# An expert pass written once, with short skips by class, in a loop without the hint for its branch back

## The chip, the cores and the metric

One NeuronCore of a Trainium2 chip runs the kernel. The metric is the device time of one execution in microseconds (us); lower is better.

## The reference

A trunk of two layers in float32 on 256 tokens of width 1024: an even layer (two kinds of attention, then a dense SwiGLU) and an odd one (convolution and chunked attention, then a mixture of eight experts), with a last RMSNorm. The change lies in the mixture of experts alone:

```python
logits = (t @ w_router).astype(jnp.float32)
top_vals, top_idx = lax.top_k(logits, TOP_K)            # 2 of 8 experts
gates = jax.nn.softmax(top_vals, axis=-1)
combine = jnp.sum(jax.nn.one_hot(top_idx, N_EXPERTS) * gates[..., None], axis=1)
for e in range(N_EXPERTS):                              # d_ff of an expert: 3584
    out = out + combine[:, e:e + 1] * swiglu(t, w_gate[e], w_up[e], w_down[e])
```

## The kernel before

**Two-part numbers.** Every weight is split into a high part (fp32r) and the remainder. ScalarE copies `raw` to `whi` (`hi`, L500), VectorE subtracts to get `wlo` (`lo`, L785), and TensorE adds up products of high and low parts. Weights come in units of 1 MB, which SyncE loads into a ring of six `raw` buffers as VectorE sets them free; `whi` and `wlo` are rings of three. ScalarE's cast of unit u + 3 waits until TensorE has finished unit u (`pe_half`), VectorE waits for the cast (`hi_done`), and TensorE waits for `lo_done`.

**A pass.** An expert has JOB = 42 units: 28 for gate and up (seven chunks of four: q = 0, 1 gate, q = 2, 3 up) and 14 for down. The tokens of an expert are gathered into up to two tiles of 128 rows. How full they are makes the expert's class, which VectorE computes before the loop from the counts: class 0 has up to 64 tokens, class 1 up to 128, class 2 up to 192, class 3 more. A half-filled tile is "folded": its low parts stand in the rows' other half, so it takes two products per cell instead of three (`products`, L1596, matmuls L1598, L1600, L1601), but its gate values need one matmul more (`fold_gate`, L1639) before ScalarE's Silu. ScalarE's work in a chunk of class 0: at q = 1 it copies the raw gate (L726), at q = 2 it runs Silu on the folded sum (L741), after q = 1 it copies the turned activations of the chunk before (`ea_hi`, L746), and in each unit it casts (L500). A whole tile has its Silu at q = 1 (L728). VectorE multiplies with the up part at q = 3 (L1145). TensorE turns a chunk (`turn_chunk`, L1658 and L1660), gathers the next expert's tokens in the down phase, and scatters the last expert's output after unit 1 (L1678, L1679).

**Control flow.** TensorE, ScalarE and VectorE each run `each_expert` (L477): a loop over seven experts whose branch back carries a prefetch hint, and then the eighth expert written out. In each, `by_class` (L457) branches on the class that was loaded from `cls_i`, and the whole pass is written four times, once for each class, in the order 3, 2, 1, 0. Each engine's instructions stand in one stream, and a pass goes straight through its body. The order of the work on each engine is the order in which the body is written. ScalarE's function-table loads are not in the source: the compiler places them.

```python
            with eng.If(cls > 0):
                with eng.If(cls > 1):
                    with eng.If(cls > 2):
                        body(3)
```

Of the kernel before, what the change touches and what calls it, by code (L numbers as in the profile page):

```python
# [118 lines left out]
def trunk(nc, w, out):  # L119

    ctx = ExitStack()
    with ctx:
# [105 lines left out]
        with ExitStack() as moe:  # L228
            with ExitStack() as tmp:
# [12 lines left out]
                sel = sb("sel", [P, T, N_EXP], F32, tmp)  # L242
                h_all = sb("h_all", [P, T, D], F32, tmp)
# [22 lines left out]
            over_f = sb("over_f", [P, 4, N_EXP], F32, moe)  # L266
            cls_i = sb("cls_i", [P, N_EXP], I32, moe)
# [182 lines left out]
        def tiles_of(cls):  # L450
            return range(1 if cls < 2 else 2)

        def folded(cls):

            return {0: 0, 2: 1}.get(cls)

        def by_class(eng, cls, body):  # L457

            with eng.If(cls > 0):
                with eng.If(cls > 1):  # L460
                    with eng.If(cls > 2):
                        body(3)
                    with eng.Else():
                        body(2)
                with eng.Else():
                    body(1)
            with eng.Else():
                body(0)

        def class_of(eng, e):  # L470
            return eng.value_load(cls_i[0:1, bass.ds(e, 1)], min_val=0, max_val=3)

# [12 lines left out]
        def _(act):  # L485
# [230 lines left out]
            def step(j, u, cls, last):  # L716

                c, q = u // 4, u % 4
                up_to = folded(cls)
                if u < 4 * EC and q == 1:  # L720
# [8 lines left out]
                    if up_to is None:  # L729
                        ins.then_inc(S["e_silu"], 2)  # L730
                if u == JOB - 1:
                    act.wait_ge(pe_half, gm(j, JOB))
                    for t in tiles_of(cls):
                        for h in range(2):
                            act.copy(y_hi[t][:, h * C:(h + 1) * C],
                                     ps[:, Y_BANK[t][h], :]).then_inc(S["y_hi_s"], 1 if cls > 1 else 2)
# [5 lines left out]
                if u % 4 == 1 and 4 < u <= 4 * EC + 1:  # L742
                    act.wait_ge(S["e_tr"], 2 * EC * j + 2 * c)
                    b0 = 0 if c == EC else 4
                    for t in tiles_of(cls):
                        ins = act.copy(ea_hi[:, 4 * c - 4:4 * c, t * P:(t + 1) * P],  # L746
                                       ps[:, b0 + t, :].rearrange("p (k s) -> p k s", k=4))
                    ins.then_inc(S["e_hi"], 1)
# [10 lines left out]
            def expert(j, last):  # L759
                cls = class_of(act, j)  # L760

                def body(cls):
                    for u in range(JOB):
                        step(j, u, cls, last)

                by_class(act, cls, body)
# [6 lines left out]
        def _(dve):  # L773
# [344 lines left out]
            dve.tensor_tensor(over_f[:, 3, :], over_f[:, 3, :], over_f[:, 2, :], ALU.add)  # L1118
# [19 lines left out]
            def step(j, u, cls, last):  # L1138

                c, q = u // 4, u % 4  # L1140
                if u < 4 * EC and q == 3:
                    dve.wait_ge(pe_half, gm(j, u + 1))
                    dve.wait_ge(S["e_silu"], 2 * EC * j + (2 * c + 2))
                    for t in tiles_of(cls):
                        ins = dve.tensor_tensor(e_a[:, t, :], ps[:, 2 + t, :], e_a[:, t, :], ALU.mult)  # L1145
                    ins.then_inc(S["e_ufree"], 1)
                if u == JOB - 1:
                    for t in tiles_of(cls):
                        for h in range(2):
                            dve.wait_ge(S["y_hi_s"], 4 * j + ((2 * t + h + 1) if cls > 1 else 2 * (h + 1)))  # L1150
                            hs = slice(h * C, (h + 1) * C)
                            ins = dve.tensor_tensor(y_lo[t][:, hs], ps[:, Y_BANK[t][h], :],
                                                    y_hi[t][:, hs].bitcast(F32), ALU.subtract)
                    ins.then_inc(S["y_lo_s"], 1)
                if not last or u + RING < JOB:
                    lo(gm(j, u + RING), (G_MOE + u + RING) % RAW)
                if u % 4 == 1 and 4 < u <= 4 * EC + 1:
                    dve.wait_ge(S["e_hi"], EC * j + c)
                    b0 = 0 if c == EC else 4
                    blk = slice(4 * c - 4, 4 * c)  # L1160
                    for t in tiles_of(cls):
                        turned = ps[:, b0 + t, :].rearrange("p (k s) -> p k s", k=4)
                        if t == folded(cls):
                            own = ea_hi[:, blk, t * P + H:(t + 1) * P]
                            ins = dve.tensor_tensor(own, turned[:, :, H:P], own.bitcast(F32), ALU.subtract)
                        else:
                            tt = slice(t * P, (t + 1) * P)
                            ins = dve.tensor_tensor(ea_lo[:, blk, tt], turned, ea_hi[:, blk, tt].bitcast(F32), ALU.subtract)
                    ins.then_inc(S["e_lo"], 1)
# [35 lines left out]
            def expert(j, last):  # L1205
                cls = class_of(dve, j)

                def body(cls):
                    for u in range(JOB):
                        step(j, u, cls, last)  # L1210

                by_class(dve, cls, body)
# [27 lines left out]
        def _(pe):  # L1240
# [355 lines left out]
            def products(dst, a_hi, a_lo, b_hi, b_lo, start, stop, own_low):  # L1596

                pe.matmul(dst, a_hi, b_hi, start=start, stop=False)  # L1598
                if not own_low:
                    pe.matmul(dst, a_lo, b_hi, start=False, stop=False)  # L1600
                return pe.matmul(dst, a_hi, b_lo, start=False, stop=stop)  # L1601

            def unit(j, u, cls):
                g, r = gm(j, u), (G_MOE + u) % RING
                if u < 4 * EC:
# [7 lines left out]
                    pe.wait_ge(lo_done, g + 1)  # L1613
                    bh, bl = cols_view(whi[:, r, :], 4), cols_view(wlo[:, r, :], 4)
                    for t in tiles_of(cls):
                        rs = slice(t * P, (t + 1) * P)
                        for k in range(4):
                            kk = u % 2 * 4 + k
                            last = products(ps[:, 2 * up + t, :], g_hi[:, kk, rs], g_lo[:, kk, rs], bh[:, k, :], bl[:, k, :],
                                            kk == 0, kk == KD - 1, t == folded(cls))  # L1620
                else:
# [5 lines left out]
                    pe.wait_ge(lo_done, g + 1)  # L1627
                    bh, bl = cols_view(whi[:, r, :], 2), cols_view(wlo[:, r, :], 2)
                    for t in tiles_of(cls):
# [107 lines left out]
```

## Time and profile before

| | us |
|---|---|
| timed runs, median of 3 | 1746.75 (1744.51 to 1749.02) |
| the profiled execution | 1743.84 |
| its span, first to last instruction | 1742.0 |
| TensorE matmuls busy | 1599.1 (92%) |
| VectorE busy | 1179.6 (68%) |
| ScalarE busy | 1036.6 (60%) |

The mean granted TensorE clock was 0.958 of full speed. In the profile PE is TensorE, PEld its weight loads, DVE VectorE, ACT ScalarE, and a q behind an engine's name is its sequencer. Matmuls are pipelined and their ends are modelled, so busy TensorE is not TensorE at its peak. A row of the windows gives a stretch, its length, the busy time (and x instructions) of PE, PEld, DVE, ACT and POOL, then the granted clock, the busy share of the DMA engines and GB/s. The eight passes of the experts fill the stretch from 528.6 to 1727.9 us. Idle time of an engine off the critical path costs nothing in itself.

### The profile page before, as it was taken

What the parts mean: (1) busy time and instruction counts of PE and PEld (TensorE: products, weight loads), DVE (VectorE), ACT (ScalarE), POOL (GpSimd) and SP (SyncE); (2) the same over time, 40 slices, a digit from 0 to 9 for tenths busy, and PEclk for the clock granted to TensorE, in tenths of its full rate; (3) what the DMA queues carried; (4) which work ended last, traced back from release to release, by engine and by line L of the source; (5) the groups of instructions that cost most, each with busy time, mean ns of one, the idle gap of its engine ahead of it and who ended that gap; (6) DMA issues with size and microseconds to landing.
All of it is one profiled execution on the core that took longest, in us unless ns stands there. A gap on an engine that the chain in (4) does not pass through costs nothing.

```text
span 1742.0 us, 20204 instructions
## 1 busy us (share of the span) xinstructions
PE 1599.1 (92%) x7183; PEld 1260.9 (72%) x7184; DVE 1179.6 (68%) x969; ACT 1036.6 (60%) x958; POOL 29.1 (2%) x35
## 2 busy tenths in 40 slices
PE   8989999999798989998979999969999699998896
PEld 6767888877576678776758888858888577767664
DVE  4534545458976978877975555445554499999797
ACT  5455543348347876776864444434454478888685
POOL 0000000006000000000000000000000000000000
PEclk9968999999889999999989999989999899999899
DMA  9501555534056998997994555536555499999995
GB/s 339 188 31 49 193 192 171 186 115 160 1 206 220 387 397 299 361 322 284 389 386 151 203 202 199 198 130 202 194 198 205 155 344 396 390 390 403 324 390 221
DMA packets 184400, 425.47 MB, mean 244 GB/s; under 512 B 8196, under 2 KB 11444, under 8 KB 184278
## 3 DMA queue, kind: packets, MB, share of 16 engines
q1 hardware_dynamic: 184278, 423.86, 67.8%
q8 instruction: 75, 1.23, 0.3%
q14 instruction: 47, 0.39, 0.1%
HBM read 422.77 MB, written 1.06 MB: 243 GB/s over the span
## 4 chain that ended last, share of the span: by engine, by line
PE 68%; issue 11%; DVE 9%; ACT 7%; DMA 4%; DVEq 1%; SPq 0%; ACTq 0%
PE ps L1598 16%; PE ps L1601 15%; PE ps L1600 7%; PE ps L1245 6%; PE ps L1243 6%; PE ps L1244 6%; DVE wlo L785 6%; ACT whi L500 4%; DMA raw<-in_od_exp_gate_dram 2%; PE ps L1658 2%; PE ps L1285 1%; DVE cv L1018 1%; DMA raw<-in_od_exp_down_dram 1%; PE ps L1678 1%; PE ps L1679 1%
## 5 line engine op out<-in xcount | busy, mean ns | idle before, releaser
L785 DVE TENSOR_TENSOR wlo<-raw,whi 128x2048 fp32r<-128x2048 f32 x399 | 909.5, 2291 | 451.4 <-ACT whi L500 447.0
L500 ACT CAST whi<-raw 128x2048 fp32r<-128x2048 f32 x399 | 762.7, 1913 | 466.3 <-PE ps L1601 295.4
L1598 PE MATMUL ps<-whi,g_hi 128*128 128x512 f32 x1120 | 481.7, 430 | 83.4 <-issue 58.7
L1601 PE MATMUL ps<-wlo,g_hi 128*128 128x512 f32 x1120 | 449.5, 401 | 0.0
L1598 PEld LDWEIGHTS ps<-whi,g_hi 128*128 128x128 f32 x1120 | 215.3, 192 | 159.8 <-issue 69.3
L1601 PEld LDWEIGHTS ps<-wlo,g_hi 128*128 128x128 f32 x1120 | 215.0, 192 | 58.7 <-issue 11.5
L1598 PE MATMUL ps<-whi,ea_hi 128*128 128x512 f32 x560 | 224.8, 401 | 5.8 <-ACT e_a L741 3.5
L1601 PE MATMUL ps<-wlo,ea_hi 128*128 128x512 f32 x560 | 221.1, 395 | 0.0
L1600 PE MATMUL ps<-whi,g_lo 128*128 128x512 f32 x336 | 134.9, 401 | 0.0
L1598 PEld LDWEIGHTS ps<-whi,ea_hi 128*128 128x128 f32 x560 | 105.2, 188 | 38.9 <-DVE wlo L785 10.0
L1601 PEld LDWEIGHTS ps<-wlo,ea_hi 128*128 128x128 f32 x560 | 105.3, 188 | 22.5
L1600 PEld LDWEIGHTS ps<-whi,g_lo 128*128 128x128 f32 x336 | 64.9, 193 | 17.3 <-issue 3.4
L1245 PE MATMUL ps<-whi,f_lo 128*128 128x512 f32 (+1 forms) x192 | 72.8, 379 | 0.0
L1243 PE MATMUL ps<-whi,f_hi 128*128 128x512 f32 (+1 forms) x192 | 72.3, 376 | 0.0
L1244 PE MATMUL ps<-wlo,f_hi 128*128 128x512 f32 (+1 forms) x192 | 72.1, 375 | 0.0
L1600 PE MATMUL ps<-whi,ea_lo 128*128 128x512 f32 x168 | 66.1, 393 | 0.0
L1145 DVE TENSOR_TENSOR e_a<-ps,e_a 128x512 f32<-128x512 f32 x70 | 46.8, 685 | 19.4 <-PE ps L1601 19.4
L1658 PEld LDWEIGHTS ps<-kept,e_a 128*128 128x128 f32 x392 | 50.3, 191 | 3.1
L1644 PE MATMUL ps<-e_raw,kept 128*128 128x512 f32 x98 | 50.4, 596 | 1.4 <-DVE x L1180 1.4
L1658 PE MATMUL ps<-kept,e_a 128*128 128x128 f32 x392 | 51.7, 275 | 0.0
L1243 PE MATMUL ps<-whi,e_hi 128*128 128x512 f32 x128 | 50.9, 398 | 0.0
L1245 PE MATMUL ps<-whi,e_lo 128*128 128x512 f32 x128 | 50.9, 398 | 0.0
(287 smaller groups left out, 1782.1 us busy)
## 6 DMA issues: line engine op xcount, KB each, us to landing
raw<-in_od_exp_gate_dram SPq DMA_DIRECT2D x112, 1024.0 KB, 6.3
raw<-in_od_exp_up_dram SPq DMA_DIRECT2D x112, 1024.0 KB, 6.2
raw<-in_od_exp_down_dram SPq DMA_DIRECT2D x112, 1024.0 KB, 7.8
raw<-in_ev_w_in_dram SPq DMA_DIRECT2D x12, 1024.0 KB, 11.4
raw<-in_ev_ffn_gate_dram SPq DMA_DIRECT2D x11, 1024.0 KB, 5.0
raw<-in_ev_ffn_up_dram SPq DMA_DIRECT2D x11, 1024.0 KB, 5.0
raw<-in_ev_ffn_down_dram SPq DMA_DIRECT2D x11, 1024.0 KB, 4.8
raw<-in_od_w_in_dram SPq DMA_DIRECT2D x10, 1024.0 KB, 5.1
```

The lines of the kernel that those rows point to most:

```text
L500: act.copy(whi[:, r, :], raw[:, s, :]).then_inc(hi_done, 1)
L785: dve.tensor_tensor(wlo[:, r, :], raw[:, s, :], whi[:, r, :].bitcast(F32), ALU.subtract).then_inc(lo_done, 1)
L1018: dve.scalar_tensor_tensor(out=cv[:, b, :], in0=uT[:, b, bass.ds(k, SEQ)], scalar=conv[:, b, bass.ds(k, 1)], in1=cv[:, b, :], op0=ALU.mult ...
L1145: ins = dve.tensor_tensor(e_a[:, t, :], ps[:, 2 + t, :], e_a[:, t, :], ALU.mult)
L1243: pe.matmul(dst, a_hi, b_hi, start=start, stop=False)
L1244: pe.matmul(dst, a_hi, b_lo, start=False, stop=False)
L1245: return pe.matmul(dst, a_lo, b_hi, start=False, stop=stop)
L1598: pe.matmul(dst, a_hi, b_hi, start=start, stop=False)
L1600: pe.matmul(dst, a_lo, b_hi, start=False, stop=False)
L1601: return pe.matmul(dst, a_hi, b_lo, start=False, stop=stop)
L1644: pe.matmul(ps[:, 6, :], kept[:, K_FOLD:K_FOLD + P], e_raw[:], start=True, stop=True).then_inc(S["e_tr"], 1)
L1658: last = pe.matmul(dst, block_in, kept[:, K_FOLD:K_FOLD + P], start=True, stop=True)
```

## The change

The four bodies become one. Inside it, what only some classes need stands under short conditions (class > 0, > 1, > 2), on TensorE in every unit, on ScalarE and VectorE where the tile's handling differs. A second table, `whole`, is computed beside the class (1 for classes 1 and 3) and loaded by TensorE and ScalarE with it; it skips the folded gate. TensorE's products are grouped by kind, and the first group waits for `hi_done` alone. Where there are two tiles, tile 1 comes before tile 0 in some steps. The loop loses the hint.

```diff
-            with nc.Fori(0, LAST, engines=[eng.engine], hint_back_edge=True) as j:
+            with nc.Fori(0, LAST, engines=[eng.engine]) as j:
```

ScalarE's step, its first and third parts:

```diff
                 if u < 4 * EC and q == 1:
-                    act.wait_ge(pe_half, gm(j, u + 1))
...
-                    for t in tiles_of(cls):
-                        if t == up_to:
-                            act.copy(e_raw[:], ps[:, t, :]).then_inc(S["e_silu"], 1)
-                        else:
-                            ins = act.activation(e_a[:, t, :], ps[:, t, :], ACT.Silu)
+                    with act.If(cls > 0):
+                        with act.If(cls > 1):
+                            gate_ready()
+                            act.activation(e_a[:, 0, :], ps[:, 0, :], ACT.Silu)
+                            with act.If(cls > 2):
+                                act.activation(e_a[:, 1, :], ps[:, 1, :], ACT.Silu).then_inc(S["e_silu"], 2)
+                            with act.Else():
+                                act.copy(e_raw[:], ps[:, 1, :]).then_inc(S["e_silu"], 1)
+                        with act.Else():
+                            gate_ready()
+                            act.activation(e_a[:, 0, :], ps[:, 0, :], ACT.Silu).then_inc(S["e_silu"], 2)
+                    with act.Else():
+                        gate_ready()
+                        act.copy(e_raw[:], ps[:, 0, :]).then_inc(S["e_silu"], 1)
...
-                if u < 4 * EC and q == 2 and up_to is not None:
-                    act.wait_ge(S["e_tr"], 2 * EC * j + (2 * c + 1))
-                    act.activation(e_a[:, up_to, :], ps[:, 6, :], ACT.Silu).then_inc(S["e_silu"], 1)
+                if u < 4 * EC and q == 2:
+                    with act.If(whole < 1):
+                        with act.If(cls > 1):
+                            act.wait_ge(S["e_tr"], 2 * EC * j + (2 * c + 1))
+                            act.activation(e_a[:, 1, :], ps[:, 6, :], ACT.Silu).then_inc(S["e_silu"], 1)
+                        with act.Else():
+                            act.wait_ge(S["e_tr"], 2 * EC * j + (2 * c + 1))
+                            act.activation(e_a[:, 0, :], ps[:, 6, :], ACT.Silu).then_inc(S["e_silu"], 1)
                 if u % 4 == 1 and 4 < u <= 4 * EC + 1:
+                    with act.If(cls > 1):
+                        act.wait_ge(S["e_tr"], 2 * EC * j + 2 * c)
+                        act.copy(ea_hi[:, 4 * c - 4:4 * c, P:SEQ], ps[:, b0 + 1, :].rearrange("p (k s) -> p k s", k=4))
```

TensorE's products of a unit (`cells(t)` gives the four cells of tile t):

```diff
+            def products(g, cls, cells):
+                pe.wait_ge(hi_done, g + 1)
+                for dst, a_hi, _, b_hi, _, first, _ in cells(0):
+                    pe.matmul(dst, a_hi, b_hi, start=first, stop=False)
+                with pe.If(cls > 0):
+                    for dst, _, a_lo, b_hi, _, _, _ in cells(0):
+                        pe.matmul(dst, a_lo, b_hi, start=False, stop=False)
+                    with pe.If(cls > 1):
...
+                        with pe.If(cls > 2):
...
+                        pe.wait_ge(lo_done, g + 1)
+                        for dst, a_hi, _, _, b_lo, _, final in cells(1):
+                            pe.matmul(dst, a_hi, b_lo, start=False, stop=final)
+                pe.wait_ge(lo_done, g + 1)
+                for dst, a_hi, _, _, b_lo, _, final in cells(0):
+                    last = pe.matmul(dst, a_hi, b_lo, start=False, stop=final)
+                last.then_inc(pe_half, 1)
```

The pass on TensorE (ScalarE's and VectorE's alike), and the second table on VectorE:

```diff
-                cls = class_of(pe, j)
-                def body(cls):
-                    for u in range(JOB):
-                        unit(j, u, cls)
...
-                by_class(pe, cls, body)
+                cls, whole = class_of(pe, j), whole_of(pe, j)
+                for u in range(JOB):
+                    unit(j, u, cls)
...
+            dve.tensor_tensor(over_f[:, 4, :], over_f[:, 0, :], over_f[:, 1, :], ALU.subtract)
+            dve.tensor_tensor(over_f[:, 4, :], over_f[:, 4, :], over_f[:, 2, :], ALU.add)
-            dve.tensor_copy(cls_i[:], over_f[:, 3, :])
+            dve.tensor_copy(cls_i[:], over_f[:, 3:5, :].rearrange("p n e -> p (n e)"))
```

VectorE's steps (the multiplication at q = 3, the low parts of `ea`, the low parts of the output) and TensorE's `turn_chunk` and `fold_gate` get conditions of the same kind.

## Rows read from the trace of the kernel before

**Rows 1.** The page: its head, and the chain that ended last, by engine

```profile
span 1742.0 us, 20204 instructions
...
PE 68%; issue 11%; DVE 9%; ACT 7%; DMA 4%; DVEq 1%; SPq 0%; ACTq 0%
```

**Rows 2.** Windows of passes 1, 4, 6: busy time by engine, clock, DMA

```profile
645.84:787.06 141.22, 133.94 (x605) 108.75 (x605) 108.25 (x68) 95.58 (x70) 0.00 (x0) 0.97 0.93 330
...
1147.75:1385.48 237.73, 224.29 (x1010) 180.72 (x1011) 118.12 (x84) 106.14 (x93) 0.00 (x0) 0.97 0.55 187
...
1497.10:1612.85 115.75, 104.83 (x478) 80.72 (x479) 110.49 (x72) 99.49 (x79) 0.00 (x0) 0.99 1.04 394
```

**Rows 3.** Timeline of PE: the first matmul of each pass, idle time before it

```profile
528.57 0.79 PE L1598 MATMUL ps<-whi,g_hi 128*128 128x512 f32 x1 [4.33 <-issue]
...
645.84 0.79 PE L1598 MATMUL ps<-whi,g_hi 128*128 128x512 f32 x1 [5.78 <-DVE wlo L785]
...
787.06 0.79 PE L1598 MATMUL ps<-whi,g_hi 128*128 128x512 f32 x1 [7.22 <-issue]
...
911.18 0.79 PE L1598 MATMUL ps<-whi,g_hi 128*128 128x512 f32 x1 [12.21 <-issue]
...
1147.75 0.79 PE L1598 MATMUL ps<-whi,g_hi 128*128 128x512 f32 x1 [13.37 <-issue]
...
1385.48 0.79 PE L1598 MATMUL ps<-whi,g_hi 128*128 128x512 f32 x1 [13.45 <-issue]
...
1497.10 0.50 PE L1598 MATMUL ps<-whi,g_hi 128*128 128x512 f32 x1 [0.20 <-DVE wlo L785]
...
1612.85 0.77 PE L1598 MATMUL ps<-whi,g_hi 128*128 128x512 f32 x1 [5.25 <-issue]
```

**Rows 4.** Branches on PE's sequencer by line: ns min/median/max, first and last start

```profile
L459 PEldq COMPARE_BRANCH  x8: 85/236/6295, 524.7 to 1606.4; - x8
...
L463 PEldq COMPARE_BRANCH  x2: 5286/5517/5748, 1130.0 to 1367.7; - x2
...
L479 PEldq COMPARE_BRANCH  x7: 97/5092/6257, 638.0 to 1605.6; - x7
...
L479 PEldq COMPARE_BRANCH  x1: 261/261/261, 1494.9 to 1494.9; - x1
```

**Rows 5.** Table loads on ACT by line: ns min/median/max, first and last start

```profile
L500 ACT ACT_TABLE_LOAD  x7: 1283/1283/1283, 528.2 to 1499.9; - x7
...
L741 ACT ACT_TABLE_LOAD  x4: 1283/1283/1283, 541.6 to 1508.9; - x4
...
L728 ACT ACT_TABLE_LOAD  x3: 1283/1283/1283, 654.3 to 1157.1; - x3
...
L709 ACT ACT_TABLE_LOAD  x1: 1283/1283/1283, 509.6 to 509.6; - x1
```

**Rows 6.** Timeline of ACT in a chunk of pass 6: start, length, idle before

```profile
1547.73 0.59 ACT L726 COPY e_raw<-ps 128x512 f32<-128x512 f32 x1 [0.98 <-PE ps L1658]
1548.21 1.91 ACT L500 CAST whi<-raw 128x2048 fp32r<-128x2048 f32 x1
1550.02 0.58 ACT L746 CAST ea_hi<-ps 128x512 fp32r<-128x512 f32 x1
1550.49 1.93 ACT L500 CAST whi<-raw 128x2048 fp32r<-128x2048 f32 x1
1552.31 0.60 ACT L741 ACTIVATE e_a<-ps 128x512 f32<-128x512 f32 x1
...
1558.10 0.58 ACT L726 COPY e_raw<-ps 128x512 f32<-128x512 f32 x1 [0.97 <-PE ps L1658]
```

**Rows 7.** Timeline of ACT: cast, table load and Silu in pass 5

```profile
1396.52 1.91 ACT L500 CAST whi<-raw 128x2048 fp32r<-128x2048 f32 x1 [3.14 <-PE ps L1601]
1398.45 1.28 ACT L741 ACT_TABLE_LOAD   x1
1399.74 0.60 ACT L741 ACTIVATE e_a<-ps 128x512 f32<-128x512 f32 x1
```

More of the change, by code:

```diff
@@ L448, in trunk, with whole_of @@
         H = P // 2
[L450 to L468, printed above, removed]
         def class_of(eng, e):
             return eng.value_load(cls_i[0:1, bass.ds(e, 1)], min_val=0, max_val=3)
+        def whole_of(eng, e):
+            return eng.value_load(cls_i[0:1, bass.ds(e + N_EXP, 1)], min_val=0, max_val=1)
         def is_(j, e):
@@ L731, in step @@
                 if u == JOB - 1:
+                    with act.If(cls > 1):
+                        act.wait_ge(pe_half, gm(j, JOB))
+                        for h in range(2):
+                            act.copy(y_hi[1][:, h * C:(h + 1) * C], ps[:, Y_BANK[1][h], :])
                     act.wait_ge(pe_half, gm(j, JOB))
[L733 to L736, printed above, removed]
+                    for h in range(2):
+                        act.copy(y_hi[0][:, h * C:(h + 1) * C], ps[:, Y_BANK[0][h], :]).then_inc(S["y_hi_s"], 1)
@@ L742, in step @@
                 if u % 4 == 1 and 4 < u <= 4 * EC + 1:
+                    b0 = 0 if c == EC else 4
+                    with act.If(cls > 1):
+                        act.wait_ge(S["e_tr"], 2 * EC * j + 2 * c)
+                        act.copy(ea_hi[:, 4 * c - 4:4 * c, P:SEQ], ps[:, b0 + 1, :].rearrange("p (k s) -> p k s", k=4))
                     act.wait_ge(S["e_tr"], 2 * EC * j + 2 * c)
[L744 to L747, printed above, removed]
@@ L748, in step @@
-                    ins.then_inc(S["e_hi"], 1)
+                    act.copy(ea_hi[:, 4 * c - 4:4 * c, 0:P],
+                             ps[:, b0, :].rearrange("p (k s) -> p k s", k=4)).then_inc(S["e_hi"], 1)
                 if u == 8:
@@ L1157, in step, with high_ready, all_low, own_low @@
                 if u % 4 == 1 and 4 < u <= 4 * EC + 1:
-                    dve.wait_ge(S["e_hi"], EC * j + c)
                     b0 = 0 if c == EC else 4
                     blk = slice(4 * c - 4, 4 * c)
[L1161 to L1169, printed above, removed]
+                    turned = [ps[:, b0 + t, :].rearrange("p (k s) -> p k s", k=4) for t in range(2)]
+                    def high_ready():
+                        dve.wait_ge(S["e_hi"], EC * j + c)
+                    def all_low(t):
+                        tt = slice(t * P, (t + 1) * P)
+                        return dve.tensor_tensor(ea_lo[:, blk, tt], turned[t], ea_hi[:, blk, tt].bitcast(F32), ALU.subtract)
+                    def own_low(t):
+                        own = ea_hi[:, blk, t * P + H:(t + 1) * P]
+                        return dve.tensor_tensor(own, turned[t][:, :, H:P], own.bitcast(F32), ALU.subtract)
+                    with dve.If(cls > 0):
+                        with dve.If(cls > 1):
+                            with dve.If(cls > 2):
+                                high_ready()
+                                all_low(1)
+                            with dve.Else():
+                                high_ready()
+                                own_low(1)
+                        high_ready()
+                        all_low(0).then_inc(S["e_lo"], 1)
+                    with dve.Else():
+                        high_ready()
+                        own_low(0).then_inc(S["e_lo"], 1)
                 if u == LEAD - 1:
@@ L1206, in expert @@
                 cls = class_of(dve, j)
[L1208 to L1212, printed above, removed]
+                for u in range(JOB):
+                    step(j, u, cls, last)
             each_expert(dve, expert)
@@ L1594, in gather @@
                 last.then_inc(S["ga_mm"], 1)
[L1596 to L1601, printed above, removed]
+            def products(g, cls, cells):
[6 more added lines that the diff above has]
+                    with pe.If(cls > 1):
+                        for dst, a_hi, _, b_hi, _, first, _ in cells(1):
+                            pe.matmul(dst, a_hi, b_hi, start=first, stop=False)
+                        with pe.If(cls > 2):
+                            for dst, _, a_lo, b_hi, _, _, _ in cells(1):
+                                pe.matmul(dst, a_lo, b_hi, start=False, stop=False)
+                        pe.wait_ge(lo_done, g + 1)
[5 more added lines that the diff above has]
+                last.then_inc(pe_half, 1)
             def unit(j, u, cls):
```

123 lines of the change are left out of this document (68 added, 55 removed).

## The prediction

> **What bounds the kernel now.** I read the page first: the span is 1742.0 us, and the chain that ended last is 68% TensorE and 11% "issue", time in which an engine waited for nothing that the profile shows [rows 1]. The profiled run took 1743.84 us, 1.8 us beside its span; the median of the three timed runs is 1746.75 us (1744.51 to 1749.02), 2.9 us above it. My sum is made against 1743.84 and moved by those 2.9 us at the end.
>
> Then the stretches, one per expert pass; one row of each kind stands in [rows 2]. By length and number of matmuls the eight passes are of three kinds: five of class 0 (passes 0, 2, 5, 6, 7; like pass 6, whose stretch has 478 matmuls in 115.75 us), one of class 1 (pass 1, 605 matmuls) and two of class 2 (passes 3 and 4, 1010 matmuls in some 237 us). The class 2 pass has TensorE busy for 224 of 237.7 us with the DMA engines at 0.55; the class 0 pass has the DMA engines at 1.04, with VectorE and ScalarE busy 95% and 86% of it.
>
> Third, the first matmul of each pass and TensorE's idle time before it [rows 3]. Seven of the eight passes start after 4.3 to 13.5 us of idle TensorE, 62 us in all, most of it "issue". Fourth, the branches by source line [rows 4]. On TensorE's sequencer a branch that falls through, or whose target is at hand, takes 0.09 to 0.26 us (the loop's branch back at 1494.9: 261 ns), but a far taken one takes 5.1 to 6.3 us: into a body (L459), over the bodies that follow (L463) or back to the loop's head (L479, median 5092 ns). The reader should see two things: each far branch costs about 5.3 us; and the branch back, which carries the hint, still costs 5.1 us in the median, although its target was named at the head of the pass.
>
> Fifth, ScalarE [rows 5 to 7]. A chunk of four gate and up units takes 10.37 us in class 0 (1547.73 to 1558.10) [rows 6]. ScalarE's function tables are loaded seven times at L500, at the head of each pass in the loop, and seven times before the first Silu of a pass (L741, L728) [rows 5]. In the steady chunk there is none: the Silu table also serves the copies.
>
> **The change, part by part.**
> *Boundaries between passes.* Before, a pass can cost TensorE three far branches; afterwards one per iteration, the branch back. The single body holds all products of class 3 (24 pairs of weight load and matmul for each of 42 units, 1008 pairs before the turns), more than any pass of before executes, so its head will not be at hand; I take 5.3 us, the level of L463's cheapest (5286 ns), for each of six taken ones. The hint's removal I cost at nothing, since hinted and unhinted far branches cost the same; bounds are 0 and 1 us each. TensorE's sequencer runs ahead of its engine: in pass 4, L463 began at 1367.7 while the last matmul ended at 1385.48 - 13.45 = 1372.0, a lead of 4.3 us; in pass 0 the branch back began at 638.0, the matmuls ended at 640.1, a lead of 2.0 us [rows 3, 4]. Loading the class and branching takes 0.8 us (1605.6 to 1606.4), and a second value load some 0.45 us more, so the first matmul comes 1.5 us after the branch. The gap is then 5.3 + 1.5 - 4.3 = 2.5 us after a class 1 or 2 pass, and 5.3 + 1.5 - 2.0, say 5.5 us with the fetch slowed beside transfers, after class 0. Against [rows 3]: into pass 0 4.33 to 1.0 (straight code): -3.3; pass 1 5.78 to 5.8: 0; pass 2 7.22 to 2.5: -4.7; pass 3 12.21 to 5.5: -6.7; passes 4 and 5 13.4 to 2.5: -10.9 each; pass 6 0.20 to 5.5: +5.3; pass 7 5.25 to 0.5 (straight on): -4.8. Sum -36. After a long gap the first matmuls run at the lower clock level (the first one of each such pass is 0.79 us, against 0.50 after the gap of 0.20); with shorter gaps some of that goes: -3. Together **-39 us**.
>
> *Table loads on ScalarE.* The kernel doesn't place these; the compiler does. The rows show its rule: the head of the loop is reached from the code before, with Exp's table (L709), and from the branch back, with Silu's. Both serve a copy, yet a load stands before the first cast of each looped pass; the last pass, after the loop, reached with Silu's table by every way, has none at L500 (x7 for 8 passes) or L741 [rows 5]. So where two ways with different tables meet, the compiler loads again. The change makes such joins inside the body. At q = 1 the arms of class 1 to 3 run Silu and the arm of class 0 only copies: join, and the next cast loads. At q = 2 the folded Silu stands under a condition: one load in it, and one at the cast after the join (q = 3), whichever class runs. That is 3 loads per chunk in class 0, none of them in the steady chunk of before. One costs 1.29 us (1398.45 to 1399.74), and the cast ahead is no longer overlapped (1.93 instead of 1.81): 1.41 us [rows 6, 7]. The Trainium skill, "ScalarE: Activation LUTs", section "What ACT_TABLE_LOAD costs", adds a drain of about 1.38 us to each switch; by it a chunk would be 3.8 us longer than below and the forecast some 1915 us. The rows show the 1.29 us, so I hold to them.
>
> ScalarE's work in a class 0 chunk, start to start [rows 6]: 4 casts at 1.81, the raw copy 0.48, the ea_hi copy 0.47, and 0.48 for the Silu, as for the copy of its size: 8.7 us of 10.37. With 3 x 1.41 it is 12.9 us. I followed the ring of three through such a chunk: each wait of ScalarE on TensorE (units of about 1.9 us) is met before ScalarE comes to it, and TensorE waits instead for the Silu and the casts. So ScalarE becomes the bound, +2.5 us for each of five full chunks and +1.7 us over the first and last (in the first, TensorE's scatter and a Silu load are there already): 14.4 us a pass, **+72 us** for five. Bounds: 11 us a pass, if idle time takes in a load, and 18 us, if each of seven chunks pays in full. In the down phase (14 units, copies alone) I expect the times of before, so nothing is given back there, and the transfers, at 1.04 before, simply get room. Pass 1 (class 1) has 3 loads a chunk also; its ScalarE was busy 95.6 of 141.2 us and comes to about the pace of TensorE: **+5** (0 to 12). Passes 3 and 4: 4 loads a chunk, 5.6 us in a chunk of about 21; ScalarE is busy 106 of 238 us, and the folded Silu still comes before TensorE needs the bank: 0 (to +8).
>
> *Short branches.* A skip that is taken costs TensorE 0.24 us (L459 when near) and ScalarE about 0.1 us, some 42 to 130 per pass. They run on the sequencer while matmuls queue ahead (the lead above) and while a 1.9 us cast or 2.3 us subtraction runs. Uncovered, they would be 42 x 0.24 = 10 us a pass. I take +2 in all, bounds 0 and 20.
>
> *The rest.* TensorE starts on hi_done rather than lo_done: it lets the first products run beside VectorE's subtraction; in a chunk set by ScalarE it is worth nothing, bounds 0 and -5. Reordering tile 1 before tile 0 in class 2, two more small VectorE operations and one wider copy in the routing: +0.3. SyncE's queue and its loads stay; they only wait longer for a free buffer.
>
> Sum: 1743.84 - 39 + 72 + 5 + 0 + 2 + 0.3 = 1784; with the 2.9 us to the median, **1786 us**.
>
> **The rivals.**
> *A, no loads inside* (the other side). If the compiler sees that a copy is served by either table, ScalarE keeps its slack and only the boundaries count: 1743.84 - 39 + 2 + 2.9 = 1710 us. For it: both tables serve copies. Against it: the seven loads at L500, which would not be there either. It decides from the point at which a chunk's loads exceed ScalarE's idle 1.7 us, that is at the second load. Chance 0.13.
> *B, half the loads.* One join load and the Silu load per chunk: 8.7 + 2.8 = 11.5 us, +1.1 per chunk, +38 in all, cancelled by the boundaries: 1745 us. Chance 0.05.
> *C, loads in every block.* Where each block that starts after a branch loads its own table, a class 0 chunk has 5 loads: 15.7 us, +5.4 per chunk, so about 31 us a pass, 155 for five and 14 for pass 1: 1743.84 - 39 + 155 + 14 + 2 + 2.9 = 1879 us. The Trainium skill states this rule for the back end ("ScalarE activation tables: per-element evaluation and per-set limits", section "Table sets in the compiler and the runtime": "per block: greedy longest run"). By that rule, the trace disagrees: the last pass's blocks have no load, and the body's block has one at L500 and another at L741 [rows 5]. Chance 0.03.
> *D, skips that fetch.* If a short taken skip often lands where the code isn't at hand, and only 10 of a pass's skips cost 5.3 us, five class 0 passes and pass 1 grow by 50 us each: 2080 us. Against it: the branch of 1494.9 and L459's median of 236 ns [rows 4]. Chance 0.03.
> *E, the hint was worth something.* Branches back of all engines 3 us dearer: 6 x 3 = 18 us, 1804 us; I keep it in the main case's range.
>
> **How the numbers follow.** The main case has 0.76. Its own range is 1755 to 1835: boundaries +-10, class 0 passes -17 to +18, pass 1 and class 2 up to +15, short branches up to +18, not all at once. To hold 8 in 10 the range goes down to 1740, which takes in B, and up to 1845. About 0.3% (5 us) is what a measurement of this kernel can tell from no change. Slower: main 0.76, C and D 0.06, less the tail: 0.81. Same: B, 0.05. Faster: A and the tail, 0.14.
>
> **What would show it.** Right: some 180 table loads in the eight passes instead of 14, three per class 0 chunk; ScalarE busy over 95% in gate chunks of 12.9 us; DMA share there down from 1.04 to 0.84; a branch back of about 5.3 us on TensorE in each of six boundaries, and gaps of 2.5 to 5.5 us instead of up to 13.5. Wrong: 14 table loads and chunks of 10.4 us (A), or branch records of several us inside a pass (D).

## The result, and the profile after

After the change the kernel takes 1849.3 us in the median of four runs (1844.23 to 1852.28), before it 1746.25 us (1744.51 to 1749.02): ratio 1.0586, 95% interval 1.0556 to 1.0615. It is slower by 103 us. The forecast was 1786 us, +39; the direction was right, but the time lies above the range (1740 to 1845 us). The page's head and chain, to set beside [rows 1]:

```profile
span 1842.4 us, 21648 instructions
...
PE 70%; ACT 12%; issue 11%; DVE 5%; DVEq 1%; ACTq 1%; DMA 0%; SPq 0%
```

TensorE still leads the chain; ScalarE's share rose from 7% to 12%. Next the table loads by line (nanoseconds, first and last start), to set beside [rows 5]:

```profile
L483 ACT ACT_TABLE_LOAD  x112: 1283/1283/1283, 528.1 to 1793.5; - x112
L739 ACT ACT_TABLE_LOAD  x35: 1283/1283/1283, 535.0 to 1791.6; - x35
L711 ACT ACT_TABLE_LOAD  x14: 1283/1283/1283, 961.0 to 1320.2; - x14
L736 ACT ACT_TABLE_LOAD  x14: 1283/1283/1283, 974.0 to 1328.6; - x14
L718 ACT ACT_TABLE_LOAD  x7: 1283/1283/1283, 673.7 to 751.4; - x7
```

These are 182 loads where there were 14, three per chunk in class 0 and 1, four in class 2: as forecast. One class 0 chunk on ScalarE, to set beside [rows 6]:

```profile
1603.75 0.59 ACT L721 COPY e_raw<-ps 128x512 f32<-128x512 f32 x1 [1.18 <-PE ps L1694]
1604.35 1.28 ACT L483 ACT_TABLE_LOAD   x1
1605.64 1.91 ACT L483 CAST whi<-raw 128x2048 fp32r<-128x2048 f32 x1
1607.46 0.57 ACT L746 CAST ea_hi<-ps 128x512 fp32r<-128x512 f32 x1
1607.93 1.90 ACT L483 CAST whi<-raw 128x2048 fp32r<-128x2048 f32 x1
1609.85 1.28 ACT L739 ACT_TABLE_LOAD   x1
1611.14 0.60 ACT L739 ACTIVATE e_a<-ps 128x512 f32<-128x512 f32 x1
1611.76 1.28 ACT L483 ACT_TABLE_LOAD   x1
1613.05 1.90 ACT L483 CAST whi<-raw 128x2048 fp32r<-128x2048 f32 x1
1615.39 1.91 ACT L483 CAST whi<-raw 128x2048 fp32r<-128x2048 f32 x1 [0.45 <-PE ps L1632]
1618.16 0.59 ACT L721 COPY e_raw<-ps 128x512 f32<-128x512 f32 x1 [0.85 <-PE ps L1694]
```

The reader should see the idle brackets: ScalarE stands 0.45 and 0.85 us in this chunk of 14.41 us, waiting for TensorE, so its own work is not the bound. And TensorE in the same chunk, around the folded Silu:

```profile
1605.87 1.50 PE L1617 MATMUL ps<-whi,g_hi 128*128 128x512 f32 x4
1607.21 1.11 PE L1632 MATMUL ps<-wlo,g_hi 128*128 128x512 f32 x4
1611.87 2.07 PE L1617 MATMUL ps<-whi,g_hi 128*128 128x512 f32 x4 [3.55 <-ACT e_a L739]
1613.74 1.62 PE L1632 MATMUL ps<-wlo,g_hi 128*128 128x512 f32 x4
1615.19 1.10 PE L1617 MATMUL ps<-whi,g_hi 128*128 128x512 f32 x4
```

It stands 3.55 us until the Silu has run, and the four matmuls that follow take 2.07 us instead of 1.10. The window over them shows the granted clock at 0.50 of full speed, the lower of the clock's two levels (1.2 GHz, not 2.4):

```profile
1611.87:1613.74 1.87, 1.87 (x5) 1.48 (x6) 1.14 (x2) 1.86 (x2) 0.00 (x0) 0.50 0.98 373
```

All waits of this kind in the changed kernel (us in total, times, the longest): six in each of the five class 0 passes.

```profile
PE ps L1617 <- ACT e_a L739: 102.3, 30, 3.6
```

**Where the 103 us are.** I measured each pass from the end of its first unit's last matmul to the end of its 42nd's. The five class 0 passes grew from 538.4 to 673.1 us (+134.7), pass 1 from 128.5 to 134.8 (+6.3), passes 3 and 4 stayed at 216.9 each. The stretches between passes shrank from 92.9 to 59.2 us (-33.7), and the first unit ended 7.0 us earlier. The sum is +100.3, the spans differ by 100.4.

The boundaries, to set beside [rows 3] and [rows 4]; in the timeline the first matmuls of passes 1 to 6:

```profile
665.80 1.64 PE L1617 MATMUL ps<-whi,g_hi 128*128 128x512 f32 x3 [6.56 <-issue]
...
807.02 1.20 PE L1617 MATMUL ps<-whi,g_hi 128*128 128x512 f32 x4 [1.77 <-issue]
...
952.48 2.07 PE L1617 MATMUL ps<-whi,g_hi 128*128 128x512 f32 x4 [6.54 <-issue]
...
1179.92 2.07 PE L1617 MATMUL ps<-whi,g_hi 128*128 128x512 f32 x4 [4.01 <-ACT whi L483]
...
1407.84 2.07 PE L1617 MATMUL ps<-whi,g_hi 128*128 128x512 f32 x4 [3.89 <-ACT whi L483]
...
1553.10 2.07 PE L1617 MATMUL ps<-whi,g_hi 128*128 128x512 f32 x4 [6.48 <-issue]
```

```profile
L462 PEldq COMPARE_BRANCH  x7: 76/6284/6389, 657.6 to 1690.6; - x7
...
L1618 PEldq COMPARE_BRANCH  x336: 67/213/3702, 522.0 to 1822.8; - x168
...
L1621 PEldq COMPARE_BRANCH  x126: 65/65/3094, 666.0 to 1396.8; - x126
```

A branch back takes 6.3 us in the median (4.2 to 6.4 for the six that are taken). The short conditions on TensorE (L1618, L1621) take 0.2 and 0.07 us in the median; four of them, each just behind the head of a pass (passes 1, 2, 5 and 6), took 2.2 to 3.7 us.

### The profile page after: what moved, and what is told of

It reads as the page before. It is cut to its first block, busy times and chain, and to the rows that moved or that the text cites. A ratio compares the mean times of both kernels' runs of the same rounds, so it can differ in the third digit from the quotient of the medians.

```text
span 1842.4 us, 21648 instructions
## 1 busy us (share of the span) xinstructions
PE 1640.1 (89%) x7183; PEld 1296.0 (70%) x7184; DVE 1183.2 (64%) x971; ACT 1262.3 (69%) x1126; POOL 29.4 (2%) x35
## 4 chain that ended last, share of the span: by engine, by line
PE 70%; ACT 12%; issue 11%; DVE 5%; DVEq 1%; ACTq 1%; DMA 0%; SPq 0%
PE ps L1617 15%; PE ps L1632 14%; PE ps L1261 6%; PE ps L1259 6%; PE ps L1260 6%; PE ps L1620 6%; PE ps L1623 4%; PE ps L1629 4%; ACT whi L483 3%; ACT L483 3%; PE ps L1694 2%; ACT L739 2%; DVE wlo L780 2%; PE ps L1301 1%; DVE cv L1013 1%
## 5 line engine op out<-in xcount | busy, mean ns | idle before, releaser
L1617 PE MATMUL ps<-whi,g_hi 128*128 128x512 f32 x896 | 308.0, 471 | 115.3 <-ACT e_a L739 84.6
L1617 PEld LDWEIGHTS ps<-whi,g_hi 128*128 128x128 f32 x896 | 184.0, 214 | 187.7 <-issue 123.4
L1632 PE MATMUL ps<-wlo,g_hi 128*128 128x512 f32 x896 | 269.3, 426 | 1.8 <-DVE wlo L780 1.8
L1632 PEld LDWEIGHTS ps<-wlo,g_hi 128*128 128x128 f32 x896 | 186.9, 209 | 52.6 <-DVE wlo L780 5.4
L1617 PE MATMUL ps<-whi,ea_hi 128*128 128x512 f32 x448 | 129.5, 412 | 21.0 <-ACT e_a L739 17.8
L1632 PE MATMUL ps<-wlo,ea_hi 128*128 128x512 f32 x448 | 128.0, 409 | 0.5
L1617 PEld LDWEIGHTS ps<-whi,ea_hi 128*128 128x128 f32 x448 | 83.2, 197 | 38.5 <-issue 16.0
L1632 PEld LDWEIGHTS ps<-wlo,ea_hi 128*128 128x128 f32 x448 | 87.0, 196 | 25.1 <-DVE wlo L780 4.2
L1620 PE MATMUL ps<-whi,g_lo 128*128 128x512 f32 x336 | 94.4, 403 | 0.0
L1623 PE MATMUL ps<-whi,g_hi 128*128 128x512 f32 x224 | 62.0, 398 | 0.0
L1629 PE MATMUL ps<-wlo,g_hi 128*128 128x512 f32 x224 | 61.4, 395 | 0.0
## 6 DMA issues: line engine op xcount, KB each, us to landing
raw<-in_ev_w_in_dram SPq DMA_DIRECT2D x12, 1024.0 KB, 11.3
```

The source lines that it names most:

```text
L1617: pe.matmul(dst, a_hi, b_hi, start=first, stop=False)
L1623: pe.matmul(dst, a_hi, b_hi, start=first, stop=False)
L1629: pe.matmul(dst, a_hi, b_lo, start=False, stop=final)
L1632: last = pe.matmul(dst, a_hi, b_lo, start=False, stop=final)
```

## The experiments

The time of the kernel before beside each was between 1744.2 and 1748.3 us.

**One table on every way.** `e1_one_table`:

```diff
+                    with act.Else():
+                        act.activation(tick[:], eps[:], ACT.Silu)
```

(the other way of `If(whole < 1)` at q = 2, on one element per partition). A class 0 pass never takes this way: for it the added line changes only where the compiler puts table loads.

> The changed kernel with one thing more: where `whole` skips the folded Silu, ScalarE runs a Silu on one element per partition, so that both ways leave q = 2 with Silu's table. Theory (the loads do it): the steady loads vanish (182 in the passes down to about 10), a class 0 chunk falls from 14.5 to 10.4 us, a class 0 pass by some 26 us, pass 1 by 5: 1849 - 5 x 26 - 5 = about 1712 us (1700 to 1730). Rival (the short skips and the new order of the products slow TensorE): loads vanish, but chunks stay above 12.5 us and the time above 1790 us.

Measured 1717.2 us (ratio to before 0.983, 0.981 to 0.985), 132 us below the changed kernel: 24 loads are left in the passes, 14 of them at the cast in the first chunk of a looped pass.

```profile
L484 ACT ACT_TABLE_LOAD  x14: 1283/1283/1283, 526.1 to 1476.5; - x14
```

The short skips and the new order are innocent. So the loads are the loss, and joins place them. The forecast for a kernel without the loads, rival A, was 1710 us. Now four chunks of pass 6, from the end of unit 8 to that of unit 24 (the first unit is 0), in the window view; first the kernel before, then the changed one, then `e1_one_table` (stretch, length, busy us of PE, PEld, DVE, ACT, POOL, clock, DMA share, GB/s):

```profile
1523.53:1565.54 42.01, 38.75 (x169) 28.67 (x170) 40.38 (x31) 36.04 (x29) 0.00 (x0) 1.00 1.05 389
```

```profile
1585.24:1645.42 60.18, 45.95 (x170) 34.78 (x169) 40.90 (x31) 52.57 (x41) 0.00 (x0) 0.84 0.79 280
```

```profile
1497.80:1538.69 40.89, 37.90 (x170) 28.81 (x169) 40.31 (x31) 36.15 (x29) 0.00 (x0) 1.00 1.04 384
```

A chunk takes 10.50, 15.05 and 10.22 us. In the changed kernel ScalarE is busy for 87% and the clock is at 0.84 of full: no engine is the bound. The next runs look for what is.

**The same loads in the kernel before.** `e6_before_loads`:

```diff
+                if u < 4 * EC and (q == 1 or q == 3) and up_to == 0:
+                    act.activation(std[:, NORMS, (q - 1) // 2:(q + 1) // 2], eps[:], ACT.Exp if q == 1 else ACT.Sqrt)
```

> The kernel before, with a one-element Exp before the cast at q = 1 and a one-element Sqrt before the cast at q = 3 in class 0 alone, so that a class 0 chunk has three loads at the places of the changed kernel and nothing else of the change. Chain theory: class 0 passes become as long as in the changed kernel, 134 to 137 us, and the kernel 1746 + 5 x 26 + 3 for the small operations: 1865 to 1890 us. Rival (part of the 26 us a pass is skips and order): class 0 passes of 122 to 130 us, 1810 to 1855 us. Sum theory: 1746 + 72 = about 1820 us.

Measured 1885.7 us (1.080, 1.076 to 1.084); the class 0 passes last 129.3 to 142.6 us, together 139 us more than before, and a chunk in the window of pass 6 is 15.2 us:

```profile
1613.89:1674.56 60.67, 46.06 (x169) 34.90 (x169) 41.18 (x31) 53.30 (x49) 0.00 (x0) 0.83 0.78 276
```

Loads at these places, with two operations of 0.2 us on one element, make the whole loss of the class 0 passes without any of the change.

**Two loads before the Silu, or behind it.** `e4_two_in_chain` adds to `e1_one_table`, before the cast:

```diff
+                if u < 4 * EC and q == 1:
+                    act.activation(tick[1][:], eps[:], ACT.Exp)
```

`e7_two_off_chain` adds there instead:

```diff
+                if u < 4 * EC and q == 3:
+                    act.activation(tick[1][:], eps[:], ACT.Exp)
+                    act.activation(tick[2][:], eps[:], ACT.Silu)
```

> e1_one_table with a one-element Exp after the raw copy at q = 1, so that two loads per chunk stand between the raw copy and the folded Silu (Exp's, then Silu's), and none at q = 3. Chain theory (a chunk is raw copy, cast, ea_hi copy, cast, Silu, two units, turn, and each load in this chain costs its 1.3 us in full, then the lower clock after TensorE's longer idle time some 1.7 us more): chunk about 14.4 us, kernel 1835 to 1860 us. Sum theory of the prediction (ScalarE's busy times added up, 8.7 + 2 x 1.4 + 0.2): 11.7 us a chunk, about 1755 us.

> e1_one_table with a one-element Exp and a one-element Silu before the cast at q = 3: two loads per chunk again, but both behind the folded Silu, where TensorE is computing units 0 and 1 of the next chunk. Chain theory: the chunk grows little, 10.4 to 11.3 us, kernel 1712 to 1750 us. Sum theory: as with the loads before the Silu, 11.7 us and about 1755 us, equal to e4_two_in_chain. A theory in which any load costs fully, wherever it stands: 14.4 us a chunk, 1835 to 1860 us.

Measured 1849.5 us (1.059) and 1758.2 us (1.006). The same windows of pass 6, the first of `e4_two_in_chain`, the second of `e7_two_off_chain`:

```profile
1588.14:1648.96 60.82, 46.19 (x169) 35.00 (x169) 42.43 (x31) 47.35 (x41) 0.00 (x0) 0.84 0.83 286
```

```profile
1530.16:1577.41 47.25, 39.57 (x169) 28.66 (x169) 40.50 (x31) 47.07 (x46) 0.00 (x0) 1.00 1.00 355
```

Two loads in one place cost 15.2 us a chunk with ScalarE busy 78%; in the other place 11.8 us with ScalarE busy 99.6%. Before the Silu a chain is the bound, behind it ScalarE's sum: there my chain theory missed (it gave at most 11.3 us), and the prediction's sum of 11.7 us held. Both bounds exist. The third load of the changed kernel, which stands behind the Silu, adds nothing: 15.05 us a chunk with it, 15.2 us here without it.

**A delay without a load.** `e10_delay_in_chain` and `e11_delay_off_chain` are `e1_one_table` with 12 small copies, right after the raw copy or right after the folded Silu:

```diff
+                        for i in range(12):
+                            act.copy(tick[3 + i], eps[:])
```

> e1_one_table with 12 copies of one element per partition (about 0.11 us each, 1.3 us together, no table load) on ScalarE right after the raw copy at q = 1, in class 0 alone. ScalarE's busy times then add up to 10.0 us a chunk, below the 10.22 us that the chunk takes. Chain theory (the way from the raw copy over the folded Silu, units 0 and 1 and the turn to the next raw copy has no slack): chunk 11.2 to 11.5 us, 1717 + 5 x 6 x 1.1 = about 1750 us. Sum theory: chunk 10.2 us, 1717 us within 4.

> e1_one_table with the same 12 small copies right after the folded Silu instead: off the chain, and ScalarE's sum of 10.0 us still below the chunk. Chain theory and sum theory both: 1717 to 1722 us. If any 1.3 us on ScalarE costs fully: 1750 us.

Measured 1767.3 us and 1718.3 us. The 12 copies took 1.12 us (start to start of their neighbours). Where the clock stayed up, the period of the raw copy went from 10.22 to 11.31 us, all of it, though ScalarE had idle time; behind the Silu nothing was lost. The kernel lost 50 us and not the 33 of 5 x 6 x 1.1, since in part of the chunks the clock fell: TensorE stood 1.83 to 1.85 us before the reader of the Silu, and the mean granted clock of the four chunks was 0.93. Chunks of 11.3 us, where it stayed up, stand beside chunks of 12.9 us, where it fell, and what decides between them stays open. First TensorE's stop, then the windows of `e10_delay_in_chain` and `e11_delay_off_chain`:

```profile
1562.92 1.19 PE L1623 MATMUL ps<-whi,g_hi 128*128 128x512 f32 x4 [1.83 <-ACT e_a L743]
```

```profile
1540.86:1589.24 48.38, 40.99 (x169) 31.13 (x169) 40.66 (x31) 40.39 (x77) 0.00 (x0) 0.93 0.97 349
```

```profile
1505.12:1546.30 41.18, 38.16 (x169) 28.67 (x169) 40.57 (x31) 39.96 (x78) 0.00 (x0) 1.00 1.04 378
```

**The clock.** `e5_warm` keeps all loads and fills TensorE's stop ahead of units 12, 16, 20 and 24:

```diff
+                        if u > 8:
+                            with pe.If(cls > 0):
+                                pass
+                            with pe.Else():
+                                pe.wait_ge(S["pt_ev"], j + 1)
+                                for _ in range(14):
+                                    pe.matmul(ps[:, 7, :], ident_m[:], g_hi[:, 0:2, :].rearrange("p k s -> p (k s)"),
+                                              start=True, stop=True)
```

> The changed kernel, all its table loads kept, with 14 matmuls of 128x512 whose result nobody reads, in class 0 before TensorE waits for the folded Silu ahead of units 12, 16, 20 and 24: they fill most of the 3.55 us in which TensorE stands there. Theory (a chunk is 12.9 us by the chain with two loads in it or by ScalarE's sum with three, and 14.5 us only because the clock falls after the idle time): these four chunks fall to 12.9 to 13.2 us, 5 x 4 x 1.5 = 30 us less, 1810 to 1830 us, clock near 0.97 in them. Rival (the 14.5 us are all waits, or the extra matmuls delay as much as they warm): 1845 us or more.

Measured 1812.4 us, 37 us below the changed kernel. Its window, and the first matmul behind the added ones:

```profile
1567.84:1620.08 52.24, 50.76 (x225) 39.32 (x225) 40.47 (x30) 51.38 (x41) 0.00 (x0) 1.00 0.87 311
```

```profile
1591.83 0.50 PE L1617 MATMUL ps<-whi,g_hi 128*128 128x512 f32 x1 [0.36 <-ACT e_a L739]
```

TensorE still waits 0.36 us for the Silu, so the added matmuls didn't delay the units behind them. A chunk takes 13.06 us, with the clock at 1.00 and ScalarE busy for 98%. That is 2.84 us above the 10.22 us of `e1_one_table`, which has the same order of work and no load: two loads of 1.28 us, and 0.14 us for each one's lost overlap with the cast ahead. The other 2.0 us of the changed kernel's chunk were the lower clock.

**The hint.** `e2_hint` is the changed kernel with it, `e8_one_table_hint` is `e1_one_table` with it, `e12_hint_tensor_only` has it on TensorE's loop alone, `e3_before_no_hint` is the kernel before without it:

```diff
-            with nc.Fori(0, LAST, engines=[eng.engine]) as j:
+            with nc.Fori(0, LAST, engines=[eng.engine], hint_back_edge=True) as j:
```

> The changed kernel with the hint for the branch back put back in. Theory (the hint does nothing for a branch this far): 1849 us within 5, and branches back of some 6.3 us on TensorE as without it. Rival E of the prediction (the hint was worth 3 us a branch): 1831 us, branches of 3 us.

> The kernel before without the hint, its bodies by class kept. Theory: 1746 us within 5. Rival E: some of the branches back (261 ns at the end of pass 5, where the next head was at hand) become 5 us, and the time rises by 5 to 18 us, 1752 to 1765 us.

> e1_one_table, the fastest so far, with the hint put back in. Theory: 1717 us within 4. Rival E: 1699 us.

> e1_one_table with the hint put back on TensorE's loop alone. With it on all three engines the time was 1694.2 us and TensorE's taken branches back fell from 6.3 to 0.4 us, while the next instruction of ScalarE and VectorE followed within 0.3 us with and without it. Theory (only TensorE's branch matters): 1694 us within 4. Rival (the other two engines' hints carry part of it): 1700 us or more.

Measured: 1823.6 us (25.7 less than without), 1761.5 us (ratio 1.009, 1.006 to 1.012; 15.7 us more), 1694.2 us (23.0 less) and 1711.5 us (5.7 less, where the runs of the two kernels overlap). The first three contradict "the hint does nothing", and the fourth contradicts "only TensorE's branch matters", which gave 1694 us. TensorE's branch back in `e2_hint`:

```profile
L462 PEldq COMPARE_BRANCH  x7: 89/440/452, 657.7 to 1658.3; - x7
```

0.44 us instead of 6.3. With TensorE's hint alone its branches are as short, yet 17 of the 23 us are missing. The trace shows them on ScalarE, at the head of a pass; first `e12_hint_tensor_only`, then `e8_one_table_hint`, at the head of the same pass:

```profile
1457.33 1.92 ACT L484 CAST whi<-raw 128x2048 fp32r<-128x2048 f32 x1
1463.97 1.28 ACT L484 ACT_TABLE_LOAD   x1 [4.73 <-issue]
```

```profile
1442.24 1.91 ACT L484 CAST whi<-raw 128x2048 fp32r<-128x2048 f32 x1
1444.85 1.28 ACT L484 ACT_TABLE_LOAD   x1 [0.70 <-DMA raw<-in_od_exp_up_dram]
```

ScalarE's branch record is 45 ns in both; what the missing hint costs shows only as 4.73 us of "issue" before the first operation of the new pass. That a fetch fills this time is my reading; that the hint removes it is measured. At the six heads of `e12_hint_tensor_only` these stops are 3.0 to 4.8 us. VectorE has no hint either in that run, but at each head its own gap ends with ScalarE's cast; no run takes the hint from one of the two alone. In `e3_before_no_hint` the same gap at the head of pass 6 is 9.31 us (none in the kernel before), and that pass alone is 11.3 us longer:

```profile
1513.51 1.28 ACT L500 ACT_TABLE_LOAD   x1 [9.31 <-issue]
```

**Why the hint had seemed useless.** `e13_far_early` and `e14_far_late` put a block of 1500 matmuls under `If(cls > 3)` on TensorE, to be skipped by a far branch.

> e8_one_table_hint (one table, hint on all engines) with a block of 1500 matmuls that no class executes, skipped by a far branch on TensorE after unit 1 of each pass. It looks for the reason why the hinted branches back of the kernel before still took 5.1 to 6.3 us: before most of them another far branch was taken in the same pass. Theory (a far branch taken between the hint and the branch back spoils the hint): the skip takes some 5 to 6 us and the branches back too, 6 x 5.9 us less the sequencer's lead. Rival (it doesn't matter): the skip takes 5 to 6 us, the branches back stay at 0.4 us.

> The same skipped block before unit 40, two units before the branch back, as the kernel before had its far branch over the other bodies at the pass's end. Theory (a far branch after the hint spoils it): branches back of 5 to 6 us again. Rival: 0.4 us.

They tell nothing: the compiler knew that the class is at most 3 and left the block out (1692.9 and 1688.8 us, as `e8_one_table_hint`). `e16_far_early2` and `e17_far_late2` read the class with the bound 7:

> e13_far_early again, with the class read on a wider bound (0 to 7), since in e13 and e14 the compiler had proved the condition false and left the block out (they are e8_one_table_hint once more). Theory (a far branch taken between the hint and the branch back spoils the hint): the skip takes some 5 to 6 us and the six branches back 5 to 6 us too. Rival: the skip 5 to 6 us, the branches back 0.4 us.

> e14_far_late again in the same way, the skipped block before unit 40. Theory: skip and branches back 5 to 6 us each. Rival: branches back 0.4 us.

Measured 1724.6 and 1714.7 us. The branch back and the skip, first of `e16_far_early2`, then of `e17_far_late2`:

```profile
L463 PEldq COMPARE_BRANCH  x7: 89/447/500, 633.0 to 1581.1; - x7
...
L1743 PEldq COMPARE_BRANCH  x8: 3391/5734/6662, 527.4 to 1589.2; - x8
```

```profile
L463 PEldq COMPARE_BRANCH  x7: 89/1600/5030, 635.2 to 1576.1; - x7
...
L1743 PEldq COMPARE_BRANCH  x8: 3694/5824/6258, 627.8 to 1688.5; - x8
```

An early far branch leaves the hint its worth (0.45 us). A late one takes most of it, it seems by nearness: where the skip ended some 1.1 us before the branch back (class 0 passes), that took 4.9 to 5.0 us; 1.8 us before it (pass 1) 1.6 us; 5.6 us before it (passes 3 and 4) 0.47 us. These are six branches of one run, and the distance changes only with the class of the pass. In the kernel before, the far skip L463 ends 0.15 us ahead of L479 at the ends of passes 3 and 4; at the end of pass 3:

```profile
L463 PEldq COMPARE_BRANCH  x1: 5286/5286/5286, 1130.0 to 1130.0; - x1
```

```profile
L479 PEldq COMPARE_BRANCH  x1: 5456/5456/5456, 1135.5 to 1135.5; - x1
```

That fits, and the theory "any far branch after the hint spoils it" does not. Not explained are the class 0 passes of the kernel before: none has a far branch at its end, yet the hinted branch back took 6257 ns after pass 2 and 264 and 261 ns after passes 0 and 5, where it took no more without the hint (235 and 230 ns in `e3_before_no_hint`).

**The earlier start.** `e9_wait_lo` is `e1_one_table` with

```diff
-                pe.wait_ge(hi_done, g + 1)
+                pe.wait_ge(lo_done, g + 1)
```

> e1_one_table with the first group of a unit's products waiting for lo_done, as in the kernel before, instead of hi_done. The prediction gave that earlier start 0 to 5 us. Theory: a class 0 chunk goes from 10.22 to some 10.4 us, which is the chunk of the kernel before, and the time to 1720 to 1726 us. Rival: nothing, 1717 us.

Measured 1720.2 us against 1717.2, with overlapping runs: not told apart from nothing. The window of pass 6 has a chunk of 10.50 us, that of the kernel before, against 10.22, so the earlier start is what shortened the chunk; over thirty chunks that would be 8 us, more than the times show.

**Loads at the loop's head.** `e15_silu_before_loop` is `e8_one_table_hint` with

```diff
+            act.activation(tick[1][:], eps[:], ACT.Silu)
             each_expert(act, expert)
```

> e8_one_table_hint with one Silu on one element per partition on ScalarE before the loop, so that both ways into the loop's head carry Silu's table. Theory of the joins (the compiler loads where the ways that meet differ): the loads left in the loop (three in the first chunk of a pass) vanish, and the first chunk, in which TensorE waits for ScalarE, gets 1 to 3 us shorter in seven passes: 1675 to 1690 us. Rival: the loads stay, 1694 us.

Measured 1676.9 us (1672.7 to 1684.4; ratio to before 0.960, 0.958 to 0.962). No load is left in the loop; the one that remains is that of the added Silu, ahead of it:

```profile
L766 ACT ACT_TABLE_LOAD  x1: 1283/1283/1283, 525.0 to 525.0; - x1
```

It is the fastest version, 69 us below the kernel before and 172 below the changed one.

## Why the prediction missed

*Loads at joins: right.* Some 180 were forecast, 182 came, three per class 0 chunk, 1.28 us each. The Trainium skill, "ScalarE activation tables: per-element evaluation and per-set limits", section "Table sets in the compiler and the runtime", has the back end place loads "per block"; rival C took that as a load after every branch. The trace disagrees: `e1_one_table` and `e15_silu_before_loop` have the same branches and almost no loads, once the tables agree on all ways.

*Cost of a class 0 chunk: this step failed.* I had written: "each wait of ScalarE on TensorE (units of about 1.9 us) is met before ScalarE comes to it ... So ScalarE becomes the bound", 12.9 us a chunk, 14.4 us a pass, +72. Measured: 15.05 us a chunk in the window of pass 6, 26.9 us more a pass, +134.7. Those 62.7 us are the whole miss of 63 us. Two things were wrong in it. First, the waits between ScalarE and TensorE were not all met ahead of time, and ScalarE's idle 1.7 us was not slack: raw copy, cast, ea_hi copy, cast, folded Silu, TensorE's units 0 and 1, its turn and the next raw copy form a ring without slack, and what stands in it costs in full (`e10_delay_in_chain`, `e4_two_in_chain`). In the changed kernel two of the three loads stand there; that this ring and ScalarE's sum then give nearly the same 13 us (`e5_warm`) hid the error from the arithmetic. Second, and larger: the sum had no term for the clock. TensorE's 3.55 us of idle time in each chunk let it fall, the units after ran at half the clock inside the same ring, and 2.0 us a chunk came on top: over six chunks that is 12 of the 12.5 us by which a pass was undersized. [Rows 3] had shown the lower level after the long gaps (0.79 us against 0.50); I used that for the boundaries and not for the stop that my own table loads make.

*Boundaries: the sum right, its reasoning wrong.* Forecast -39, measured -33.7 between the passes and -7.0 at the entry. TensorE's gaps were 1.8 us (pass 2), 3.9 and 4.0 us (passes 5 and 4) and 6.5 to 6.6 us (passes 1, 3 and 6), where 2.5 and 5.5 us were forecast. The branch back was 6.3 us instead of 5.3, and in four of six boundaries a second fetch of 2.2 to 3.7 us followed at a short skip (rival D, in that place only). But "the hint's removal I cost at nothing ... bounds are 0 and 1 us each" failed: it cost 25.7 us, 4.3 per boundary, outside its bounds. The total came out since I had priced the branch at the far rows; with the hint it would have been some 26 us better. Rival E was the true mechanism, undersized: 3 us a boundary against 4.3. The Trainium skill, "Runtime: NRT & Kernel Launch", section "Instruction fetch mechanics", says that a taken branch to code outside the fetched window waits for a fetch; the trace agrees, with 6.3 us for the branch back against 0.2 us for a short skip.

*Pass 1* +5 forecast, +6.3 measured; *passes 3 and 4* 0 and 0.0; *short branches* +2: nothing to see in `e1_one_table`, whose class 0 chunks are shorter than before. *Signs in the profile:* the count of loads came about as said, and the DMA share nearly so (0.79, forecast 0.84); "ScalarE busy over 95% in gate chunks of 12.9 us" did not (87%, 15.05 us), and it was the one sign that named the bound. *The drain* that the Trainium skill, "ScalarE: Activation LUTs", section "What ACT_TABLE_LOAD costs", adds to a switch isn't in the rows: a cast ends at 1609.83, the load starts at 1609.85 and the Silu at 1611.14, and two loads in the ring cost 2.84 us in `e5_warm`, 1.42 us each.

## What to carry to other kernels

When work is merged under runtime conditions, let ScalarE leave every way of a condition, and enter the loop, with the same function table: a Silu of one element, on a way that the class 0 passes never take, was worth 132 us here. An engine's idle time per period is slack only off the ring that sets the period; follow that ring through all engines, and where it makes TensorE stand, price the lower clock too. Judge a prefetch hint for a branch by taking it away on every engine, not by one engine's branch records.

## What the hardware showed that I had not expected

A far branch back without the hint is recorded differently by engine: on TensorE it is the branch's own 6.3 us; on ScalarE the branch lasts 45 ns and the first operation of the new pass comes late as "issue", by 3.0 to 4.8 us in `e12_hint_tensor_only` and 9.3 us at the head of pass 6 in `e3_before_no_hint`. The share of busy time alone does not tell the clock in these rows: in `e7_two_off_chain` TensorE was busy for 84% of the window at a granted clock of 1.00, in `e10_delay_in_chain` for 85% at 0.93, and there with a longest stop of 1.85 us; in the changed kernel, with its stop of 3.55 us, 76% at 0.84.
